# Attention tails taken one token tile at a time, and the first addition of the gated branches given to GpSimd

**Profiler page.** One profiled execution on the slowest core, in us unless ns is written; L12 is line 12 of the kernel. 1 busy time (PEld: TensorE's weight loads), 2 busy tenths in 40 slices (PEclk: granted clock), 3 DMA queues, 4 the chain that ended last, 5 costly groups with the idle time before them and its releaser, 6 DMA issues.

```text
span 2524.7 us, 29446 instructions
## 1 busy us (share of the span) xinstructions
PE 2419.3 (96%) x11422; PEld 1992.2 (79%) x11422; DVE 1708.7 (68%) x1501; ACT 1420.4 (56%) x1353; POOL 8.7 (0%) x12
## 2 busy tenths in 40 slices
PE   7899999998999999999999999989989999998998
PEld 5688888787787878787878787867878888786887
DVE  5555655844888888888888888866456556645655
ACT  4444444543677677777777777755644444553542
POOL 1000000000000000000000000000000000000000
PEclk9999999998999999999999999999999999998999
DMA  6354554423798989998989898845325544433552
GB/s 247 125 190 169 200 183 167 170 82 140 266 352 337 352 338 346 340 352 337 352 326 354 336 343 336 341 178 200 117 100 183 183 184 183 167 117 125 184 190 110
DMA packets 81538, 587.17 MB, mean 233 GB/s; under 512 B 9169, under 2 KB 9169, under 8 KB 10801
## 3 DMA queue, kind: packets, MB, share of 16 engines
q1 hardware_dynamic: 80736, 582.39, 62.0%
q0 software_dynamic: 720, 3.64, 0.4%
HBM read 584.94 MB, written 1.05 MB: 232 GB/s over the span
## 4 chain that ended last, share of the span: by engine, by line
PE 89%; DVE 5%; ACT 3%; issue 2%; DMA 1%; DVEq 0%; SPq 0%; ACTq 0%
PE U L1405 13%; PE Y L1405 13%; PE U L1407 13%; PE U L1406 13%; PE Y L1407 13%; PE Y L1406 13%; PE Y L1618 2%; PE Y L1752 1%; PE T L1645 1%; ACT w_hi L759 1%; DVE w_lo L859 1%; PE T L1551 1%; PE T L1828 1%; PE U L1633 1%; ACT w_hi L551 1%
## 5 line engine op out<-in xcount | busy, mean ns | idle before, releaser
L859 DVE TENSOR_TENSOR w_lo<-raw,w_hi 128x2048 fp32r<-128x2048 f32 x215 | 491.2, 2290 | 249.4 <-ACT w_hi L551 249.2
L1405 PE MATMUL U<-w_hi,x_hi 128*128 128x512 f32 x1520 | 598.2, 394 | 13.0 <-DVE x_lo L903 7.9
L1407 PE MATMUL U<-w_lo,x_hi 128*128 128x512 f32 x1520 | 593.2, 390 | 0.0
L1406 PE MATMUL U<-w_hi,x_lo 128*128 128x512 f32 x1520 | 592.6, 390 | 0.0
L551 ACT ACTIVATE w_hi<-raw 128x2048 fp32r<-128x2048 f32 x215 | 411.6, 1921 | 263.5 <-PE Y L1407 162.3
L1234 DVE TENSOR_TENSOR w_lo<-arena,w_hi 128x2048 fp32r<-128x2048 f32 x192 | 438.1, 2292 | 101.2 <-ACT w_hi L759 101.2
L759 ACT ACTIVATE w_hi<-arena 128x2048 fp32r<-128x2048 f32 x192 | 367.2, 1917 | 120.3 <-PE Y L1407 66.2
L1405 PE MATMUL Y<-w_hi,t_hi 128*128 128x512 f32 x1000 | 399.2, 399 | 16.0 <-DVE t_lo L1254 14.6
L1407 PE MATMUL Y<-w_lo,t_hi 128*128 128x512 f32 x1000 | 392.9, 393 | 0.0
L1406 PE MATMUL Y<-w_hi,t_lo 128*128 128x512 f32 x1000 | 392.0, 392 | 0.0
L1234 DVE TENSOR_TENSOR w_lo<-raw,w_hi 128x2048 fp32r<-128x2048 f32 x144 | 329.0, 2292 | 43.0 <-ACT w_hi L759 42.9
(11 more groups left out here) (217 smaller groups left out, 1797.6 us busy)
## 6 DMA issues: line engine op xcount, KB each, us to landing
arena<-in_w_expert SPq DMA_DIRECT2D x192, 1024.0 KB, 5.2
raw<-in_w_expert SPq DMA_DIRECT2D x144, 1024.0 KB, 5.0
raw<-in_w_layer SPq DMA_DIRECT2D x126, 1024.0 KB, 4.8
raw<-in_w_first SPq DMA_DIRECT2D x89, 1024.0 KB, 4.9
arena<-in_mem SPq DMA_DIRECT2D x2, 1024.0 KB, 4.8
arena<-in_gv POOLq DMA_DIRECT2D x1, 1536.0 KB, 13.5
h<-in_x SPq DMA_DIRECT2D x1, 1024.0 KB, 5.3
out<-xr SPq DMA_DIRECT2D x2, 512.0 KB, 2.6
```

The lines of the kernel that those rows point to most:

```text
L859: dve.tensor_tensor(w_lo[:, s, :], raw[:, s, :], w_hi[:, s, :].bitcast(F32), ALU.subtract).then_inc(lo_ready, 1)
L1405: pe.matmul(acc, a_hi, b_hi, start=first, stop=False)
L1406: pe.matmul(acc, a_lo, b_hi, start=False, stop=False)
L1407: return pe.matmul(acc, a_hi, b_lo, start=False, stop=last)
```

**Starting point.**

- Time, median of 3 runs: 2535.98 us
- The profiled execution's own time: 2526.44 us
- Its span: 2524.7 us
- PE (TensorE matmuls) busy: 2419.3 us, 96%
- DVE (VectorE) busy: 1708.7 us, 68%
- ACT (ScalarE) busy: 1420.4 us, 56%
- POOL (GpSimd) busy: 8.7 us, 0%, 12 instructions
- Mean granted TensorE clock: 0.984 of full speed
- Share of PE in the chain that ended last: 89%

**Reference program.**

```python
# forgetting attention (16 heads of 64)
o = softmax(causal(q @ k.T * scale + cum_log_f_q - cum_log_f_k)) @ v
h = h + (o * sigmoid(gate)) @ w_out

# hybrid layer, twice
h = rms_norm(x, g_mix); z = h @ w_in
gates = sigmoid(z[..., o3:].reshape(B, S, 3, D))
o_a = dilated_mixer(...)      # 128 wide
o_b = moba_attn(...)          # 384 wide
o_m = memory_attn(...)        # 256 wide
y = gates[0] * (o_a @ w_pa) + gates[1] * (o_b @ w_pb) + gates[2] * (o_m @ w_pm)
x = x + y @ w_o
x = x + square(relu(rms_norm(x, g_mlp) @ w_up)) @ w_down
```

**Modification.** In the tail of each attention, tile 0's output is turned into two free banks of Y while the last softmax item is still under way, and split there. In a layer, the branch products run first for all six parts of tile 0 and then for tile 1; y of tile 0 is turned before tile 1's last two parts. VectorE gates branch by branch and tile by tile; GpSimd adds branches 0 and 2 into `xr`, and VectorE adds branch 1. In the first attention the last half unit of the gate projection moves behind the last softmax item, and its sigmoid is taken in two parts. In the spatial stage two weight splits of VectorE stand ahead of its spatial work instead of behind it.

```diff
+KB = 6
+BRANCH = [0, 2, 2, 1, 1, 1]
-           + [("oT", g) for g in range(4)] + [("nM", g) for g in range(4)])
+           + [("oT", g) for g in (2, 3)] + [("nM", g) for g in range(4)])
-           + [("oT2", g) for g in range(3)] + [("yT", g) for g in range(4)] + [("nU", g) for g in range(4)]
+           + [("oT2", g) for g in (2, 3)] + [("yT", g) for g in range(4)] + [("nU", g) for g in range(4)]
-BESIDE1 = [[0], [1], [2], [3], [4, 5], [6, 7], []]
+BESIDE1 = [[0], [1], [2], [3], [4, 6], [5], [7]]
+AHEAD1 = [("bi", 2, 0), ("bi", 2, 0), ("bi", 2, 1), ("bi", 2, 1), ("bi", 3, 0), None, None]
+        def branch_banks(br):
+            return {0: [Y[:, 0, :], Y[:, 1, :]], 2: [U[:, 0, :], U[:, 1, :]], 1: [Y[:, 2, :], Y[:, 3, :]]}[br]
+        def pj_no(br, t, l):
+            return (l * NT + t) * 3 + (0, 2, 1)[br] + 1
+        def o0_no(l=None):
+            return 2 if l is None else 2 + 2 * l + 2
...
 # GpSimd
-            pool.wait_ge(o_done, o_no(1, DEPTH - 1))
-            pool.dma_start(gfin, gfin_d.partition_broadcast(P)).then_inc(s_gfin, 16)
+            for l in range(DEPTH):
+                if l == DEPTH - 1:
+                    pool.wait_ge(o_done, o_no(1, l))
+                    pool.dma_start(gfin, gfin_d.partition_broadcast(P)).then_inc(s_gfin, 16)
+                for t in range(NT):
+                    pool.wait_ge(branch, pj_no(2, t, l))
+                    pool.tensor_tensor(xr[:, t, :], gat[:, t, 0:D], gat[:, t, 2 * D:3 * D], ALU.add).then_inc(two_sums, 1)
...
 # ScalarE
+            def split_o0(dest, chunks, l=None):
+                act.wait_ge(o0_turned, 1 if l is None else l + 2)
+                for g in range(2):
+                    k = slice(4 * g, min(4 * g + 4, chunks))
+                    n = k.stop - k.start
+                    act.activation(dest[:, k, 0:P], Y[:, g, 0:n * P].rearrange("p (k n) -> p k n", k=n),
+                                   ACT.Copy).then_inc(o0_hi, 1)
...
             softmax(ITEMS1, beside1)
-            split_rows("oT", x_hi, None)
+            ahead(("bi", 3, 1))
+            act.wait_ge(unit_used, used(("bi", 3, 1)))
+            act.activation(gate_t[:, 1, BANK:2 * BANK], side[1], ACT.Sigmoid, scale=late("KV", 1)).then_inc(proj_out, 1)
+            split_rows("oT", x_hi, None, start=2)
...
                 evac_gate(NG - 1)
+                ahead(("pj", 1), l)
+                split_rows("yT", x_hi, None, l, groups=2)
                 ahead(("pj", 2), l)
-                split_rows("yT", x_hi, None, l)
+                split_rows("yT", x_hi, None, l, start=2)
...
 # VectorE
+            def split_o0(hi_d, lo_d, chunks, l=None):
+                for g in range(2):
+                    dve.wait_ge(o0_hi, o0_no(l) - 1 + g)
+                    k = slice(4 * g, min(4 * g + 4, chunks))
+                    n = k.stop - k.start
+                    dve.tensor_tensor(lo_d[:, k, 0:P], Y[:, g, 0:n * P].rearrange("p (k n) -> p k n", k=n),
+                                      hi_d[:, k, 0:P].bitcast(F32), ALU.subtract).then_inc(o0_done, 1)
...
+            ahead(("au", 0, 1))
             for j in range(0, NT * A_GROUPS, 2):
...
             softmax(ITEMS1, beside1, finish1)
             dve.wait_ge(o_done, o_no(1))
+            dve.wait_ge(proj_out, proj(("bi", 3)))
             output_gate(1)
-            split_rows("oT", x_hi, x_lo, None)
+            ahead(("bi", 3, 1))
+            split_rows("oT", x_hi, x_lo, None, start=2)
...
+                def branch_sums(br, t):
+                    if (br, t) == (1, 1):
+                        dve.wait_ge(unit_used, used(("pj", 2), l))
+                    else:
+                        dve.wait_ge(pj_sums, pj_no(br, t, l) - l)
+                    gate_branch(br, t, lambda t, n: branch_banks(br)[n]).then_inc(branch, 1)
+                def all_branches(t):
+                    branch_sums(1, t)
+                    dve.wait_ge(branch, pj_no(1, t, l))
+                    dve.wait_ge(two_sums, l * NT + t + 1)
+                    dve.tensor_tensor(xr[:, t, :], xr[:, t, :], gat[:, t, D:2 * D], ALU.add).then_inc(xr_ready, 1)
+                dve.wait_ge(proj_out, proj(("in", NQ + GATES[-1]), l))
+                branch_sums(0, 0)
                 ahead(("pj", 0), l)
-                dve.wait_ge(proj_out, proj(("in", NQ + GATES[-1]), l))
-                dve.wait_ge(unit_used, used(("pj", 0), l))
-                for t in range(NT):
-                    last = gate_branch(0, t, sums_Y)
...
+                branch_sums(2, 0)
+                all_branches(0)
+                branch_sums(0, 1)
+                branch_sums(2, 1)
                 ahead(("pj", 1), l)
-                split_rows("yT", x_hi, x_lo, None, l)
+                split_rows("yT", x_hi, x_lo, None, l, groups=2)
+                all_branches(1)
                 ahead(("pj", 2), l)
+                split_rows("yT", x_hi, x_lo, None, l, start=2)
...
 # TensorE
+            def turn_o0(chunks, l=None):
+                pe.wait_ge(*((xr_ready, xr_no("O0")) if l is None else (o_done, o_no(0, l))))
+                for c in range(chunks):
+                    last = pe.transpose(Y[:, c // 4, c % 4 * P:(c % 4 + 1) * P], xr[:, 0, c * P:(c + 1) * P], ident)
+                last.then_inc(o0_turned, 1)
...
                     if i + 1 < len(items):
                         logits(i + 1)
+                    else:
+                        turn_o0(KC if l is None else 6, l)
                     beside(i)
...
+                pe.wait_ge(o0_done, o0_no(l))
+                for kc in range(KB):
+                    if kc == 3:
                         pe.wait_ge(proj_out, proj(("in", NQ + GATES[-1]), l))
+                    branch_part(kc, 0)
+                pe.wait_ge(t_done, filled(("oT2", 3), l))
+                for kc in range(KB):
+                    if kc == 4:
+                        turn_first("yT", xr, y_rows, l)
+                    branch_part(kc, 1)
                 out_moved("wo", "yT", xr, y_rows, lambda l=l: turn_first("nU", h, h_tile("U", l), l), l)
```

More of the change, by code:

```diff
@@ L152 @@
 LATE = {k: n for n, k in enumerate(["A", "F", "KV", "M", "X", "Mem", "U"])}
-XRS = {k: n for n, k in enumerate(["O0", "O", "M", "O2", "Y0", "Y"])}
+XRS = {k: n for n, k in enumerate(["O0", "O", "M", "Y0", "Y"])}
 H_STAGE = {k: n for n, k in enumerate(["A", "F", "B", "X", "U"])}
@@ L383, in program @@
         pv_done = sem("pv_done")
+        gate_tile0 = sem("gate_tile0")
+        two_sums = sem("two_sums")
+        bi_tile0 = sem("bi_tile0")
+        o0_turned = sem("o0_turned")
+        o0_hi = sem("o0_hi")
+        o0_done = sem("o0_done")
         o_done = sem("o_done")
@@ L443, in xr_no @@
             n = XRS[key] + 1
-            return n if l is None else l * 3 + n
+            return n if l is None else l * 2 + n
         def rs_no(key, l=None):
@@ L519, in _ @@
             for t in range(NT):
-                sp.wait_ge(xr_ready, xr_no("M") + DEPTH * 3 + t + 1)
+                sp.wait_ge(xr_ready, xr_no("M") + DEPTH * 2 + t + 1)
                 sp.dma_start(out[0, t * P:(t + 1) * P, :], xr[:, t, :]).then_inc(s_out, 16)
@@ L579, in split_rows @@
                     last.then_inc(t_split, 1)
[L581 to L586, removed]
             def split_moved(name, dest, gain, before, last, after, l=None):
@@ L649, in softmax @@
                         pT_copy(i, l)
+                    if i + 1 == len(items):
+                        split_o0(*((x_hi, KC) if l is None else (t_hi, 6)), l)
                     if i + 1 == len(items):
@@ L714, in beside1 @@
             def beside1(i):
[L716 to L720, removed]
+                if i in (-1, 3):
+                    evac_part(QKVG[{-1: 5, 3: 6}[i]], side)
+                if i == 4:
+                    act.wait_ge(bi_tile0, 1)
+                    act.activation(gate_t[:, 0, BANK:2 * BANK], side[0], ACT.Sigmoid,
+                                   scale=late("KV", 0)).then_inc(gate_tile0, 1)
+                if AHEAD1[i + 1]:
+                    ahead(AHEAD1[i + 1])
             softmax(ITEMS1, beside1)
-            split_rows("oT", x_hi, None)
+            ahead(("bi", 3, 1))
+            act.wait_ge(unit_used, used(("bi", 3, 1)))
+            act.activation(gate_t[:, 1, BANK:2 * BANK], side[1], ACT.Sigmoid, scale=late("KV", 1)).then_inc(proj_out, 1)
+            split_rows("oT", x_hi, None, start=2)
             split_moved("nM", x_hi, gains(G_M), ("bo", 2), ("bo", 3), ("bo", 3))
@@ L830, in _ @@
                 ahead_gate(11)
-                split_pairs("oT2", t_hi, 3, l)
+                act.wait_ge(t_filled, filled(("oT2", 2), l))
+                act.activation(t_hi[:, 0:4, P:S], T[:, 0, :].rearrange("p (k n) -> p k n", k=4), ACT.Copy).then_inc(t_split, 1)
+                act.wait_ge(t_filled, filled(("oT2", 3), l))
+                act.activation(t_hi[:, 4:6, P:S], T[:, 1, 0:S].rearrange("p (k n) -> p k n", k=2), ACT.Copy).then_inc(t_split, 1)
                 evac_gate(NG - 1)
```

(83 more changed lines are left out.)

**Outcome.** The edit saved 1.4% of the run time.

The changed kernel took 2499.0 us (median of 4 runs, 2496.4 to 2501.6) against 2533.6 us for the kernel before in its 4 runs (2530.9 to 2536.2): 34.6 us less, a ratio of 0.9863 with a 95% interval of 0.9846 to 0.9880. That lies on the lower edge of the range of 2499 to 2521 us.

The account below looks back on a forecast made before the run. TensorE, busy 96% of the span, was taken to bound the kernel. Gains of 21 us (both layers), 3 us (first tail) and 4 us (spatial stage) gave 2536 - 28 = 2508 us, range 2499 to 2521 us.

Parts of the forecast that it names:

- what the layers' gain was put down to: Both layers' attention tails: tile order, early turn of y and GpSimd's addition remove waits and half-pace products, 10 to 11 us a layer.
- The second step that failed, the spatial stage: Spatial stage: two splits move into VectorE's idle time ahead of its spatial work, the 4.29 us wait goes, 4 us.
- The third, the first tail: First attention's tail: splitting tile 0 inside the softmax saves 1 + 2.4 us, less about half a microsecond of new waits, 3 us.
- The way to the slower side: Layers' tails: GpSimd's addition is long or slows VectorE, each tail ends 6.5 us later, 2542 us; chance of slower 0.04.
- The two small terms: The forecast gains outside the layers: 4 us in the spatial stage and 3 us in the first attention's tail.

**Why the forecast was right in direction, short in size and wrong about the cause in the layers.**

**The main cause.** About 22 us of the 34.6 us come from the tails of the two layers: with only those tails put back the kernel took 2521.0 us. VectorE's order of instructions there is enough to win them. With TensorE's products in the old order, the additions on VectorE and only VectorE's queue rearranged, so that the split of tile 0's y and the low halves of the output weights come as soon as what they need is there, the kernel took 2498.3 us, as fast as the change at 2499.0 us (ratios to the kernel before of 0.9873 and 0.9863, with overlapping intervals). Before, VectorE took tile 1's gating, tile 1's addition and a weight (4.8 us in all) ahead of that split, and put the next weight behind the split of tile 1's y, although its high half had been ready for 16.8 us. TensorE waited 4.4 us for the split and 3.8 us for that weight, and ran twelve products at half clock after each.

**The step that failed: what the layers' gain was put down to.** I counted 10 to 11 us a layer; the traces show 11.3 and 9.6 us. (By its own terms the sum was 13 us less 1 to 2 us, so 11 to 12 us.) But I gave the credit to TensorE's order by tiles, to y being turned before the last two products, and to GpSimd's addition. None of these is needed. With y of tile 0 turned behind all products the kernel took 2498.8 us, with the additions on VectorE 2501.1 us, and with the order by tiles undone and VectorE rearranged 2498.3 us. The trace of the kernel before showed VectorE's queue between the sum of y, done at 1878.64 us, and its split, begun at 1883.40 us; I read the name of the releaser and not what that engine had done just before. That the size came out all the same is in part luck: 1 us was held back without a reason, and the wait of 2.29 us below was not counted.

**What is left in the layers.** I left 1 to 2 us of waits a layer, for the second output weight, and thought them too short to slow TensorE. The wait is 1.11 us, and the clock behind it is 1.00; that its length decided this is not shown, since in the first tail of before a wait of 1.07 us was followed by products at 0.50. What I had not counted is another wait of 2.29 us for the low half of the second branch weight, which the changed VectorE program puts behind the first gating: its high half is ready at 1851.0 us and the low half begins at 1859.7 us. With that one weight moved forward the kernel took 2491.3 us.

**The second step that failed, the spatial stage: the term was too small.** I counted the wait of 4.29 us and rounded it to 4. With only VectorE's two weight splits moved ahead of the spatial work, the stage takes 6.2 us less, and the kernel took 2523.3 us beside 2532.7 us. What I put at nothing is the clock behind the wait: 0.63 of full speed over 2.8 us and 0.85 over 4.6 us in the kernel before, 2.8 x 0.37 + 4.6 x 0.15 = 1.7 us lost, and 1.00 in the kernel after. I had counted the same effect in the layers.

**The third, the first tail: the term was too small.** I counted 3 us; it is 5.4 us (35.14 to 29.76 us). I took the wait of 1.07 us and the twelve products at half clock. The trace of before also has a wait of 1.60 us for the gated output ahead of the first turn and one of 0.87 us inside the last softmax item, which had no product beside it; half a gate unit now stands there. What is left is one wait of 1.11 us.

**The way to the slower side did not come.** I had feared that GpSimd's addition would be long or slow VectorE. GpSimd's addition takes 2.39 us for tile 0 and 4.40 us for tile 1, and neither ends a wait of TensorE's that is listed.

**The sum.** 28 us were forecast, 34.6 us measured. The two small terms account for 2.2 + 2.4 = 4.6 us of the difference of 6.6 us. The rest I do not place: the four executions of either kernel spread over about 5 us.

**What to carry to other kernels.**

When TensorE waits for a small operation of VectorE, read VectorE's own rows just before it: if the operation's inputs were ready earlier, reordering that queue is a cheap cure; here it was worth as much as restructuring the matrix work. Count with every wait the products behind it that run at the lower clock; here they added 1.7 to 2.4 us to a wait of about 4 us. And when a change does several things at once, undo them one by one before giving any of them the credit.

**What the runs showed of the hardware that was not expected.**

**The same wait lowers the clock in one place and not in the other.** The wait of 2.29 us in the branch products is followed by products at full clock in the first layer of the changed kernel (first one 0.50 us long, clock 1.00) and at 0.50 in the second (0.80 us). With the additions on VectorE both layers are slow behind it (0.79 and 0.80 us), with y turned late only the second (0.50 and 0.80 us). It is worth about 1.5 us: the changed kernel's two tails, 54.94 and 56.41 us, are otherwise the same program. So the wait's length alone does not decide it. The Trainium skill, "TensorE: Matmul & The Clock Gate", Part 1, says that the clock knows two levels, half and full, and that how many products run cold varies from run to run; the granted clocks of 0.50 and 1.00 and these pairs agree with it.

**Unchanged code moves by as much as a small change.** From the first tail to the first layer's tail the traces took 1234.4 us before, 1234.4 us with the change in the spatial stage alone, 1239.5 us after, 1239.7 us with the layers' tails put back and 1236.3 us with VectorE rearranged. In the experts, windows of some 98 us had a mean granted clock of 1.00 in the trace before and 0.98 in the one after:

```profile
690.00:787.90 97.90, 95.58 (x446) 78.39 (x445) 82.22 (x52) 71.01 (x50) 0.00 (x0) 1.00 0.91 350
```

```profile
681.40:780.90 99.50, 97.18 (x446) 79.55 (x445) 82.23 (x52) 71.01 (x50) 0.00 (x0) 0.98 0.89 344
```

The same 446 matmuls take 1.6 us more. What sets this off is open. The other 1.6 us, ahead of the first attention's last maximum, are a slow clock too: from 509.6 to 513.2 us of the trace after, ahead of the first softmax item, the granted clock is 0.56, and a product of 128x512 takes about 0.63 us, where the same products, from 514.95 us on in the trace before, take 0.39 to 0.47 us. That stretch took 332.6 us before and with the change in the spatial stage alone, and 334.1 to 334.2 us in every kernel that has the new first tail. Why the clock fell there is not shown. The profiled execution of the kernel before took 2526.44 us, less than all four of its timed runs, so the two spans differ by 24.9 us only, where the timed medians differ by 34.6 us: stage lengths say where a gain lies, and the timed runs say how large it is.

**GpSimd's addition took 2 us longer beside a VectorE subtraction.** GpSimd's two additions in a layer are of the same shape; the second took 2.0 us longer. From the timelines of GpSimd and VectorE after:

```profile
1865.44 2.39 POOL L562 TENSOR_TENSOR xr<-arena 128x1024 f32<-128x1024 f32 x1 [1279.56 <-DVE arena L1396]
...
1873.10 2.28 DVE L900 TENSOR_TENSOR w_lo<-raw,w_hi 128x2048 fp32r<-128x2048 f32 x1
1873.26 4.40 POOL L562 TENSOR_TENSOR xr<-arena 128x1024 f32<-128x1024 f32 x1 [5.44 <-DVE arena L1396]
```

It began 0.16 us behind VectorE's subtraction of two SBUF operands; if it could only start when that ended, at 1875.38 us, it took 2.28 us from there, as the first one did. VectorE's subtraction took its usual 2.28 us. In the second layer the same pair shows 2.39 and 4.40 us, and with y turned late or the branch weight moved forward it is 2.39 and 4.34 to 4.39 us. The Trainium skill, "SBUF — State Buffer", "Who interferes with whom", says that a VectorE instruction with two SBUF inputs and a GpSimd instruction that reads SBUF hold a common port in turn, whichever starts first; this pair agrees with it.
